# Router logits per token tile, norms and rows of tiles 0 to 3 made in the mixer, one fp32 slot table, later loads

## The chip, the core and the metric

The kernel runs on one core of a Trainium2 chip. The metric is the device time of one execution in microseconds (us). The core's engines run side by side, each through its own list of instructions, and wait for each other on semaphores: PE (TensorE) multiplies matrices, DVE (VectorE), ACT (ScalarE) and POOL (GpSimd) work on rows, SP (SyncE) issues most DMAs. PEld is PE's load of the standing operand.

## What is computed

A decoder trunk of two layers on 1024 tokens of width 1024, all float32. Cut to what matters here:

```python
for l in range(2):
    h = rms_norm(x, attn_norm[l])
    proj = h @ w_in[l]                       # GLA, gMLP and conv columns
    x = x + concat([gla, gmlp, conv]) @ w_out[l]
    h = rms_norm(x, ffn_norm[l])             # rows h, gathered by the experts
    g_logits = h @ w_rg + b_rg               # 4 groups
    e_logits = h @ w_re + b_re               # 32 experts
    # top-1 group, top-2 experts in it; slot table: which token stands in which
    # of 51 blocks of 128 slots, sorted by expert
    x = x + sum over both picks of weight * (silu(xb @ w_gate[e]) * (xb @ w_up[e])) @ w_down[e]
out = rms_norm(x, final_norm)
```

## The kernel before

X stays in SBUF as 8 token tiles of 128 tokens (j = 0 to 7). Each layer L has three phases, with a wait of all engines between: mixer, route, experts. A last phase does the final norm.

**Mixer.** Two halves of 512 tokens (tiles 0 to 3, then 4 to 7). In each, PE goes through 72 weight chunks in fixed order, eight (k = 0 to 7) of each group: gk_u, qk, v, g, vg, conv0, conv1, out0, out1, so conv0 is chunks 40 to 47. A chunk is loaded by SP into a ring of 4 (load n waits until POOL has done chunk n - 4), rounded by ACT into `w_hi` (L605; ring of 5: it waits until PE has used chunk n - 5), subtracted by POOL into `w_lo` (`split`, L374), and then multiplied by PE (L586) in three products per tile. `high_to(half, group, k)` emits ACT's w_hi up to that chunk. Between them stand ACT's copies of finished banks (`tile_out`, L643), and for the next half's norm `square` (L133, a square with its sum; four in the middle of half 0, tiles 4 to 7, after the v tile_outs). POOL turns sums into reciprocal roots: `row_rstds` (L138, then a pow, L139) before the split of (vg, 4), hr (L396) before (conv0, 4), gr (L400) before (conv0, 6). DVE runs the GLA recurrence, and in L1 first adds the experts' outputs YT of layer 0 to X (`add_experts`, L146); those of tiles 4 to 7 (two STTs each) stand right after the low parts of h. SP issues the rows of tiles 4 to 7 together, at n = 3.

**Route.** ACT squares all 8 tiles (L1101), DVE scales the sums (L1189), POOL takes the pow (L1086) into rs. PE transposes X tile by tile (`x_transpose`, L1125, ring of three bank pairs), DVE and ACT copy to XT (L1186, L1105), DVE folds the norm's gain into the router weights w_rg (L1192, after the router's loads). The logits (`logits_of`, L1132) hold w_rg (36 columns) standing and move 512 tokens of XT; ACT copies them to LT (L1111), PE transposes them back (L1147), and DVE multiplies by rs into LG (L1200), from which it goes on to the choice of group and experts (L1202, L1214, L1206 and on). The rows h that the experts gather are made in between: DVE makes five (`Hr`, L1197), ACT and POOL three (L1108, L1090), SP stores all eight. DVE's order is written out: the five Hr rows stand ahead of LG.

The slot table: `hot_b` (L1279) marks a pair's block among 51, `hot_v` holds hot_b times the token in the tile (L1283, DVE) and times the tile number (L1092, POOL), `hot_p` (L1286, two halves) marks the place in the block, all bf16; PE adds 16 products of hot_p and hot_v's 102 columns (L1167), and DVE joins both numbers (L1291 to L1298).

**Experts.** 51 blocks; for each, ACT rounds weights into high parts (L1464), DVE subtracts low parts (L1526), PE multiplies. In the last block ACT and DVE split w_down (dn_hi, dn_lo, two units each) after the hidden rows' high part (hbT_hi, L1492) and low part (L1557), and PE's y products (L1624 to L1626) follow.

Of the kernel before, what the change touches and what calls it, by code (L numbers as in the profile page):

```python
# [21 lines left out]
BF16 = mybir.dt.bfloat16  # L22
I32 = mybir.dt.int32
ALU = mybir.AluOpType
# [25 lines left out]
def build(nc, x, attn_norm, w_in, w_gk_up, b_gk, gla_norm, gmlp_norm, w_spatial, b_spatial, w_conv,  # L50
# [22 lines left out]
    with ExitStack() as whole:  # L73
# [18 lines left out]
        q_map = sb("q_map", [P, NT, TOP_K])  # L92
# [4 lines left out]
        halo = sb("halo", [P, 2, CONV_K - 1])  # L97
        Wtok = sb("Wtok", [P, NT, TOP_K])
# [32 lines left out]
        def square_row(out, j, sumsq):  # L131

            nc.scalar.activation(out, X[:, j, :], ACT.Square, accum_out=row_ss[:, j:j + 1]).then_inc(sumsq, 1)  # L133

        def row_rstds(pool, link, tiles, sumsq, rstd_ready):

            pool.wait_ge(sumsq, tiles.stop)
            link(nc.gpsimd.tensor_scalar(row_ss[:, tiles], row_ss[:, tiles], 1.0 / D, EPS, ALU.mult, ALU.add))  # L138
            nc.gpsimd.tensor_tensor(row_rstd[:, tiles], row_ss[:, tiles], minus_half[:, tiles],  # L139
                                    ALU.pow).then_inc(rstd_ready, tiles.stop - tiles.start)  # L140
# [16 lines left out]
        def constants(g, link):  # L157
# [20 lines left out]
            link(g.iota(q_map[:], pattern=[[1, NT], [NT, TOP_K]], base=0, channel_multiplier=0,  # L178
# [3 lines left out]
        def mixer(L):  # L182
            with ExitStack() as ctx:
# [42 lines left out]

                sems = []
# [29 lines left out]
                const_ready = sem("const_ready")  # L257
                added, sumsq, rstd_ready, pool_step = sem("added"), sem("sumsq"), sem("rstd_ready"), sem("pool_step")
# [65 lines left out]
                def mixer(block):  # L324
                    @block.sync
                    def _(sp):
# [12 lines left out]
                        for n, (name, kind, k, ncols) in enumerate(chunks * HALVES):  # L339
# [6 lines left out]
                            if n == RAW - 1:  # L346
# [14 lines left out]
                                for j in range(HT_, NT):  # L361
                                    load_rows(j)

                    @block.gpsimd
                    def _(pool):
# [16 lines left out]
                        for i in range(HT_):  # L382
                            row_rstds(pool, link, slice(i, i + 1), sumsq, rstd_ready)
# [209 lines left out]
                    def _(act):  # L593
# [51 lines left out]
                        for half in range(HALVES):  # L645
                            high_to(half, "qk", 2)
# [11 lines left out]
                            high_to(half, "v", 2)  # L658
                            for j in range(4):
# [15 lines left out]
                            if half + 1 < HALVES:  # L675
                                for i in range(HT_):
                                    act.wait_ge(sumsq, (half + 1) * HT_ + i)
# [1052 lines left out]
```

## Time and profile before

| what | value |
|---|---|
| median of three runs (1650.72 to 1653.18) | 1652.49 us |
| the profiled execution's own time | 1650.34 us |
| its span, first to last instruction | 1648.5 us |
| PE busy | 1481.6 us, 90% of the span |
| DVE, ACT, POOL busy | 62%, 53%, 39% |
| mean granted clock of PE | 0.954 of 2.4 GHz |

By the timeline, L0's mixer takes 0 to 412 us, its route phase 412.6 to 462, its experts to 792; L1's phases take 798 to 1216, to 1267 and to 1598; the final norm the rest. The span starts at 0 of the timeline; about 1.8 us of the execution lie outside it. Where PE is busy without a gap, another engine's saving changes nothing; where PE waits, the timeline names in brackets how long the engine sat idle and who released it.

### The profile page before, as it was taken

The page shows a single profiled execution, that of the slowest core. Times are in us where ns is not written, and L with a number is a line of the kernel's source. Part 1 is how long each engine was busy: PE and PEld are TensorE (multiplying, and loading weights), DVE is VectorE, ACT ScalarE, POOL GpSimd, SP SyncE. Part 2 cuts the span into 40 slices and gives each one's busy share as a digit, 9 for nine tenths or more (in the row PEclk, how much of TensorE's full clock was granted, in tenths as well). Part 3 has the DMA queues.
Part 4 walks back from the last instruction along what each step waited for, and adds up shares of the span by engine and source line. Part 5 has one row for each costly group of instructions (what it writes and reads, how often), then busy time and mean ns, then how long its engine had stood idle before and what let it go on. Part 6 is the DMA issues. An engine that isn't in the chain of part 4 may idle for free. (4 is left out here: it accounts for less than half of the span.)

```text
span 1648.5 us, 23335 instructions
## 1 busy us (share of the span) xinstructions
PE 1481.6 (90%) x7558; PEld 1187.6 (72%) x7558; DVE 1020.8 (62%) x1444; ACT 881.0 (53%) x1395; POOL 642.7 (39%) x501
## 2 busy tenths in 40 slices
PE   7999999999669999999399999999993999999970
PEld 6877887777358887778387878878761788777750
DVE  2326321361879999999462442224448899999957
ACT  6623444331458788877363343523342788787842
POOL 5536345353323332222274544525522234322313
PEclk9999999999879999999699999999996999999985
DMA  6323233231579999997632232313335999999937
GB/s 210 84 51 93 69 91 90 55 87 58 200 271 354 379 380 373 359 371 272 243 112 68 63 107 73 98 53 76 104 110 187 340 361 364 367 374 378 371 132 307
DMA packets 139760, 335.31 MB, mean 203 GB/s; under 512 B 28176, under 2 KB 61232, under 8 KB 131504
## 3 DMA queue, kind: packets, MB, share of 16 engines
q1 hardware_dynamic: 118960, 294.56, 51.4%
q0 software_dynamic: 19008, 33.60, 5.5%
q10 hardware_dynamic: 1728, 6.29, 1.0%
q8 instruction: 40, 0.66, 0.2%
q14 instruction: 24, 0.20, 0.0%
HBM read 323.88 MB, written 46.14 MB: 224 GB/s over the span
## 5 line engine op out<-in xcount | busy, mean ns | idle before, releaser
L374 POOL TENSOR_TENSOR w_lo<-w_raw,w_hi 128x512 fp32r<-128x512 f32 (+3 forms) x288 | 354.4, 1247 | 389.8 <-ACT w_hi L605 389.8
L1526 DVE TENSOR_TENSOR gu_lo<-R_gu,gu_hi 128x1024 fp32r<-128x1024 f32 x256 | 298.5, 1218 | 18.8 <-ACT gu_hi L1464 18.8
L1464 ACT ACTIVATE gu_hi<-R_gu 128x1024 fp32r<-128x1024 f32 x256 | 253.4, 1054 | 79.6 <-DMA R_gu<-in_w_up_dram 44.0
L605 ACT ACTIVATE w_hi<-w_raw 128x512 fp32r<-128x512 f32 (+3 forms) x288 | 154.9, 559 | 198.7 <-PE bank L586 174.6
L1397 POOL DMA_INDIRECT XB<-h_rows,idx_in x68 | 108.3, 1592 | 286.7 <-PE bank L1585 260.2
L1595 PE MATMUL bank<-gu_hi,xT_hi 128*128 128x512 f32 x512 | 207.8, 406 | 12.1 <-DVE xT_lo L1532 11.8
L1597 PE MATMUL bank<-gu_hi,xT_lo 128*128 128x512 f32 x512 | 201.6, 394 | 0.0
L1596 PE MATMUL bank<-gu_lo,xT_hi 128*128 128x512 f32 x512 | 201.0, 393 | 0.0
L586 PE MATMUL bank<-w_hi,hT_hi 128*128 128x512 f32 (+2 forms) x512 | 179.2, 350 | 2.1 <-DVE hT_lo L752 1.0
L586 PE MATMUL bank<-w_hi,hT_lo 128*128 128x512 f32 (+2 forms) x512 | 173.0, 338 | 0.0
L586 PE MATMUL bank<-w_lo,hT_hi 128*128 128x512 f32 (+2 forms) x512 | 173.0, 338 | 0.0
L1422 POOL DMA_INDIRECT y_rows<-YB,idx_out x64 | 94.3, 1474 | 189.1 <-DVE YB L1573 176.3
L1526 DVE TENSOR_TENSOR dn_lo<-R_dn,dn_hi 128x1024 fp32r<-128x1024 f32 x128 | 151.4, 1224 | 8.7 <-ACT dn_hi L1464 8.4
L586 PE MATMUL bank<-hT_hi,w_hi 128*128 128x512 f32 x320 | 128.4, 401 | 0.2 <-POOL w_lo L374 0.2
L1464 ACT ACTIVATE dn_hi<-R_dn 128x1024 fp32r<-128x1024 f32 x128 | 128.5, 1059 | 0.0
L1595 PEld LDWEIGHTS bank<-gu_hi,xT_hi 128*128 128x128 f32 x512 | 97.0, 189 | 40.5 <-issue 18.4
L586 PE MATMUL bank<-hT_hi,w_lo 128*128 128x512 f32 x320 | 125.0, 391 | 0.0
L586 PE MATMUL bank<-hT_lo,w_hi 128*128 128x512 f32 x320 | 124.8, 390 | 0.0
L815 DVE COPY_PREDICATED PT<-causal,bank 128x256 f32<-128x256 int32 x32 | 12.5, 446 | 161.4 <-PE bank L471 161.4
L1624 PE MATMUL bank<-dn_hi,hbT_hi 128*128 128x512 f32 x256 | 106.7, 417 | 6.1 <-DVE dn_lo L1526 6.1
L1597 PEld LDWEIGHTS bank<-gu_hi,xT_lo 128*128 128x128 f32 x512 | 96.9, 189 | 21.1
L586 PEld LDWEIGHTS bank<-w_hi,hT_hi 128*128 128x128 f32 x512 | 96.5, 189 | 20.4 <-issue 5.5
(238 smaller groups left out, 2856.8 us busy)
## 6 DMA issues: line engine op xcount, KB each, us to landing
R_gu<-in_w_gate_dram SPq DMA_DIRECT2D x128, 512.0 KB, 6.4
R_gu<-in_w_up_dram SPq DMA_DIRECT2D x128, 512.0 KB, 14.6
R_dn<-in_w_down_dram SPq DMA_DIRECT2D x64, 1024.0 KB, 13.8
w_raw<-in_w_in_dram SPq DMA_DIRECT2D x96, 256.0 KB, 2.7
w_raw<-in_w_out_dram SPq DMA_DIRECT2D x64, 256.0 KB, 2.7
w_raw<-in_w_in_dram SPq DMA_DIRECT2D x64, 192.0 KB, 2.5
YT<-y_rows SPq DMA_DIRECT2D x20, 512.0 KB, 10.7
h_rows<-Hr SPq DMA_DIRECT2D x16, 512.0 KB, 2.8
```

What stands on the lines that cost most here:

```text
L374: g.tensor_tensor(w_lo[:, n % SPLIT, 0:ncols], raw, hi.bitcast(F32), ALU.subtract).then_inc(w_lo_ready, 1)
L586: ins = mm(dst, a, b, start=(kk == 0 and m == 0), stop=(kk == KT - 1 and m == 2))
L605: a(w_hi[:, n % SPLIT, 0:ncols], w_raw[:, n % RAW, 0:ncols], ACT.Copy).then_inc(w_hi_ready, 1)
L815: v.copy_predicated(out=PT[:].rearrange("p (a b) c -> p b a c", b=2)[:, b], mask=causal2, data=banks[6 + b][:, 0:2 * P].rearrange("p (a c) ...
L1397: g.indirect_dma_start(out=XB[s][:], out_offset=None, in_=h_dram[:, :], in_offset=bass.IndirectOffsetOnAxis(ap=idx_in[s][:, 0:1], axis=0), ...
L1422: g.indirect_dma_start(out=y_dram[:, :], out_offset=bass.IndirectOffsetOnAxis(ap=idx_out[s][:, 0:1], axis=0), in_=YB[s][:], in_offset=None ...
L1464: a(hi, raw, ACT.Copy).then_inc(unit_hi[u], 1)
L1526: v.tensor_tensor(lo, raw, hi.bitcast(F32), ALU.subtract).then_inc(unit_lo[u], 1)
L1595: mm(bk_gu[s][:], xT_hi[:, k, :], gu_hi[s][:, k, :], start=first, stop=False)
L1596: mm(bk_gu[s][:], xT_hi[:, k, :], gu_lo[s][:, k, :], start=False, stop=False)
L1597: ins = mm(bk_gu[s][:], xT_lo[:, k, :], gu_hi[s][:, k, :], start=False, stop=last)
L1624: mm(bk_y[o][:], hbT_hi[:, m, :], dn_hi[:, m, cols], start=first, stop=False)
```

## The change

1. **Route.** `logits_of(j)` now works on one token tile: the 128 x 128 tile of XT stands, w_rg's 36 columns move, and the result has the tokens as rows, in one bank, so LT and the transposes back go. ACT and DVE each copy one half of every XT tile. The logits of tile j - 3 stand behind the transposes of tile j.
2. **Rows.** Sums, roots and rows h of tiles 0 to 3 are made in half 1 of the mixer: ACT's four squares between the w_hi of gk_u (out VG), `row_rstds` of POOL before the split of (qk, 0), four STTs of DVE at the start of the half into O, Q and VG, with the gain in K; SP loads the gain at chunk 72 and stores the rows behind loads of v. ACT waits for the stores before the qk tile_outs, which write Q. The route phase keeps tiles 4 to 7: four squares, four scales of ACT, four products of POOL, four stores; DVE makes no Hr row.
3. **Slot table.** All in fp32 and one number: hot_v is hot_b times the row number plus one, one product of 128 x 816 on DVE; 16 products with 51 columns; one op less behind them.
4. **Later loads and norms.** In half 0, SP issues the rows of tiles 4 to 7 at chunks 8, 10, 12, 14. In L1, add_experts for them stands in the GLA loop of half 0, one tile after each state update. ACT's four squares of tiles 4 to 7 come after the vg tile_outs (out Z), POOL's row_rstds before (conv0, 7), and DVE waits for the squares before conv(0).
5. **Last expert block.** Its dn_hi and dn_lo splits come one block earlier, behind silu and hidden.

```diff
 # mixer, SP
-                                for j in range(HT_, NT):
-                                    load_rows(j)
+                            i = n - NCHUNK - 2 * KT
+                            if 0 <= i < HT_:
+                                sp.wait_ge(row_ready, i + 1)
+                                sp.dma_start(h_dram[i * P:(i + 1) * P, :], row_buf[i]).then_inc(rows_stored, 16)
+                            late = n - 2 * RAW
+                            if late >= 0 and late % 2 == 0 and late // 2 < HT_:
+                                load_rows(HT_ + late // 2)
 # mixer, POOL
-                            if (half, name, k) == (0, "vg", 4):
-                                row_rstds(pool, link, slice(HT_, NT), sumsq, rstd_ready)
+                            if (half, name, k) == (0, "conv0", 7):
+                                pool.wait_ge(sumsq, NT)
+                                row_rstds(link, slice(HT_, NT), rstd_ready)
+                            if (half, name, k) == (1, "qk", 0):
+                                pool.wait_ge(ffn_sumsq, HT_)
+                                row_rstds(link, slice(0, HT_), ffn_rstd_ready, ffn_ss, ffn_rstd)
 # mixer, ACT
+                            if half:
+                                for i in range(HT_):
+                                    high_to(half, "gk_u", 3 + i)
...
+                                    square_row(flat_of(VG), i, ffn_sumsq, ffn_ss)
...
+                            if half:
+                                act.wait_ge(rows_stored, 16 * HT_)
 # mixer, DVE
+                                for i in range(HT_):
+                                    v.scalar_tensor_tensor(out=row_buf[i], in0=X[:, i, :], scalar=ffn_rstd[:, i:i + 1],
+                                                           in1=row_gain, op0=ALU.mult, op1=ALU.mult).then_inc(row_ready, 1)
...
+                                if L and half == 0:
+                                    add_experts(dve, link, YT[HT_ + i], HT_ + i, x_loaded[HT_ + i], added)
 # route, PE
-                                ins = mm(bk_log[h][0:NLOG, :], w_rg[:, k, :], XT[:, k, h * BANK:(h + 1) * BANK],
+                                ins = mm(bk_log[:, j * NLOG:(j + 1) * NLOG], XT[:, k, j * P:(j + 1) * P], w_rg[:, k, :],
 # route, DVE
-                        for j in range(ROWS_DVE):
-                            v.scalar_tensor_tensor(out=Hr[:, j, :], in0=X[:, j, :], scalar=rs[:, j:j + 1],
-                                                   in1=gain[:], op0=ALU.mult, op1=ALU.mult).then_inc(row_dve, 1)
-                        dve.wait_ge(logits_tr, 1)
+                        dve.wait_ge(logits, NT)
...
+                        v.tensor_tensor(hot_v[:], hot_b[:], row_no[:].rearrange("p j k -> p (j k)").unsqueeze(2)
+                                        .broadcast_to([P, NQ, NCOL]), ALU.mult).then_inc(hot_v_ready, 1)
 # experts, ACT (DVE alike, with low)
-                            for u in range(GU_UNITS, UNITS):
-                                high(u, s, i + 1, b + 1)
+                            if next_ahead:
+                                for u in range(GU_UNITS, UNITS):
+                                    high(u, s, i + 1, b + 1)
...
+                            if next_ahead and not second_ahead:
+                                for u in range(GU_UNITS, UNITS):
+                                    high(u, 1 - s, i + 1, b + 2)
```

Three places show what moved. A row is the line, the operation, what it writes and reads, its shape and how often it stands there in a row.

ACT in half 0 of L0's mixer, from the copies of the GLA output O to the first conv tile_out (SQ), before and after:

```order
L605 ACTIVATE w_hi<-w_raw 128x384 x3
L683 ACTIVATE O<-bank 128x2x128 x2
L605 ACTIVATE w_hi<-w_raw 128x384
L643 ACT_TABLE_LOAD
L643 ACTIVATE VG<-bank 128x256 x4
L605 ACTIVATE w_hi<-w_raw 128x384 x7
L643 ACTIVATE SQ<-bank 128x512
```

```order
L626 ACTIVATE w_hi<-w_raw 128x384 x3
L709 ACTIVATE O<-bank 128x2x128 x2
L626 ACTIVATE w_hi<-w_raw 128x384
L664 ACT_TABLE_LOAD
L664 ACTIVATE VG<-bank 128x256 x4
L135 ACTIVATE Z,row_ss<-X 128x1024 x4
L626 ACTIVATE w_hi<-w_raw 128x384 x7
L664 ACTIVATE SQ<-bank 128x512
```

The squares of tiles 4 to 7 now stand between the vg tile_outs and seven w_hi, of which the first two are conv0's k = 4 and 5.

POOL in the same half, from the first vg splits to the last of out0 and out1, before and after (hr and gr are the roots for the GLA heads and the gMLP gate):

```order
L374 TENSOR_TENSOR w_lo<-w_raw,w_hi 128x256 x4
L138 TENSOR_SCALAR row_ss<-row_ss 128x4
L139 TENSOR_TENSOR row_rstd<-row_ss,minus_half 128x4
L374 TENSOR_TENSOR w_lo<-w_raw,w_hi 128x256 x4
L374 TENSOR_TENSOR w_lo<-w_raw,w_hi 128x384 x4
L396 TENSOR_TENSOR hr<-hs,minus_half 128x16
L374 TENSOR_TENSOR w_lo<-w_raw,w_hi 128x384 x2
L400 TENSOR_TENSOR gr<-gs,minus_half 128x16
L374 TENSOR_TENSOR w_lo<-w_raw,w_hi 128x384 x10
L374 TENSOR_TENSOR w_lo<-w_raw,w_hi 128x512 x16
```

```order
L390 TENSOR_TENSOR w_lo<-w_raw,w_hi 128x256 x8
L390 TENSOR_TENSOR w_lo<-w_raw,w_hi 128x384 x4
L417 TENSOR_TENSOR hr<-hs,minus_half 128x16
L390 TENSOR_TENSOR w_lo<-w_raw,w_hi 128x384 x2
L421 TENSOR_TENSOR gr<-gs,minus_half 128x16
L390 TENSOR_TENSOR w_lo<-w_raw,w_hi 128x384
L139 TENSOR_SCALAR row_ss<-row_ss 128x4
L140 TENSOR_TENSOR row_rstd<-row_ss,minus_half 128x4
L390 TENSOR_TENSOR w_lo<-w_raw,w_hi 128x384 x9
L390 TENSOR_TENSOR w_lo<-w_raw,w_hi 128x512 x16
```

The pair of row_ss and row_rstd moved behind gr, ahead of conv0's last split.

ACT in L0's route phase, before and after:

```order
L1101 ACTIVATE sq,ss<-X 128x1024 x8
L1105 ACTIVATE XT<-bank 128x4x128 x4
L1108 ACTIVATE Hr<-X,rs 128x1024 x3
L1111 ACTIVATE LT<-bank 36x512 x2
L1113 ACT_TABLE_LOAD
L1113 ACTIVATE g_ex<-hot 128x32
L1115 ACTIVATE e_dif<-e_dif 128x8
```

```order
L135 ACTIVATE sq,ffn_ss<-X 128x1024
L1131 ACTIVATE XT<-bank 128x4x128
L135 ACTIVATE sq,ffn_ss<-X 128x1024
L1131 ACTIVATE XT<-bank 128x4x128
L135 ACTIVATE sq,ffn_ss<-X 128x1024
L1131 ACTIVATE XT<-bank 128x4x128
L135 ACTIVATE sq,ffn_ss<-X 128x1024
L1131 ACTIVATE XT<-bank 128x4x128 x5
L1135 ACTIVATE Hr<-X,ffn_rstd 128x1024 x4
L1137 ACT_TABLE_LOAD
L1137 ACTIVATE g_ex<-hot 128x32
L1139 ACTIVATE e_dif<-e_dif 128x8
```

Four squares are gone, the rest alternate with XT copies, of which there are eight, and a fourth Hr scale stands there for POOL's fourth product.

## Rows read from the trace of the kernel before

**Rows 1.** Windows view, router: PE, PEld, DVE, ACT, POOL busy, clock, DMA share, GB/s
```profile
439.50:462.00 22.50, 3.42 (x27) 2.43 (x27) 18.46 (x60) 0.44 (x2) 1.55 (x1) 0.52 0.56 205
```
**Rows 2.** Timeline (start us, us, ...) of DVE, SP; then a load to landing
```profile
419.21 0.45 DVE L1192 TENSOR_TENSOR w_rg<-w_rt,ffn_gain_col 128x288 f32<-128x288 f32 x1
...
427.23 12.37 DVE L1197 SCALAR_TENSOR_TENSOR Hr<-X,rs,ffn_gain 128x1024 f32<-128x1024 f32 x5
439.52 0.45 DVE L1200 TENSOR_TENSOR LG<-bank,rs 128x288 f32<-128x288 f32 x1
...
440.83 0.18 DVE L1206 TENSOR_TENSOR eq<-LG,m 128x32 f32<-128x32 f32 x1
...
415.14 0.43 SPq L1064 DMA_DIRECT2D b_rt<-in_b_router_expert_dram  x1
...
b_rt<-in_b_router_expert_dram SPq DMA_DIRECT2D x1, 16.0 KB, 4.0
```
**Rows 3.** Timeline of PE, then of its weight loads (PEld), router of L0
```profile
426.51 10.49 PE L1132 MATMUL bank<-XT,w_rg 128*36 128x512 f32 x24
...
437.68 0.32 PEld L1147 LDWEIGHTS bank<-ident,LT 36*128 36x128 f32 x4 [0.42 <-ACT LT L1111]
...
418.86 0.14 PEld L1125 LDWEIGHTS bank<-ident,X 128*128 128x128 f32 x1
...
420.91 0.86 PEld L1125 LDWEIGHTS bank<-ident,X 128*128 128x128 f32 x8 [0.71 <-DVE XT L1186]
```
**Rows 4.** Summaries of lines L1197 and L1090 (min/median/max ns); ACT timeline, L1108
```profile
L1197 DVE SCALAR_TENSOR_TENSOR Hr<-X,rs,ffn_gain x10: 1271/3358/3419, 427.2 to 1243.6; 128x1024 f32<-128x1024 f32 x10
...
L1090 POOL TENSOR_TENSOR Hr<-Hr,ffn_gain x6: 2356/3320/3323, 428.4 to 1239.2; 128x1024 f32<-128x1024 f32 x6
...
427.12 3.21 ACT L1108 ACTIVATE Hr<-X,rs 128x1024 f32<-128x1024 f32 x3
```
**Rows 5.** Timeline of DVE, then of PE, slot table of L0
```profile
453.49 1.01 DVE L1279 TENSOR_TENSOR hot_b<-iota_b,high 128x816 bf16<-128x816 bf16 x1
454.53 1.82 DVE L1283 TENSOR_SCALAR hot_v<-hot_b,tok 128x816 bf16<-128x816 bf16 x1
...
457.63 0.84 PE L1167 MATMUL bank<-hot_v,hot_p 128*128 128x102 bf16 x8 [7.31 <-DVE hot_p L1286]
458.68 0.86 PE L1167 MATMUL bank<-hot_v,hot_p 128*128 128x102 bf16 x8 [0.21 <-DVE hot_p L1286]
```
**Rows 6.** Timeline of ACT, then of POOL, second half of L0's mixer half 0
```profile
76.78 1.05 ACT L133 ACTIVATE VG<-X 128x1024 f32<-128x1024 f32 x1
...
81.38 1.14 ACT L605 ACTIVATE w_hi<-w_raw 128x512 fp32r<-128x512 f32 x2
...
130.74 0.96 ACT L605 ACTIVATE w_hi<-w_raw 128x384 fp32r<-128x384 f32 x2
133.22 0.53 ACT L605 ACTIVATE w_hi<-w_raw 128x384 fp32r<-128x384 f32 x1 [1.52 <-PE bank L586]
...
139.34 0.53 ACT L605 ACTIVATE w_hi<-w_raw 128x384 fp32r<-128x384 f32 x1 [1.51 <-PE bank L586]
...
111.64 1.02 POOL L139 TENSOR_TENSOR row_rstd<-row_ss,minus_half 128x4 f32<-128x4 f32 x1 [0.15 <-POOL row_ss L138]
...
135.13 3.35 POOL L400 TENSOR_TENSOR gr<-gs,minus_half 128x16 f32<-128x16 f32 x1
138.45 5.76 POOL L374 TENSOR_TENSOR w_lo<-w_raw,w_hi 128x384 fp32r<-128x384 f32 x5
```
**Rows 7.** Timeline of DVE, then of POOL, start of L1
```profile
828.70 15.98 DVE L146 SCALAR_TENSOR_TENSOR X<-YT,Wtok,X 128x1024 f32<-128x1024 f32 x8
...
828.24 18.82 POOL L374 TENSOR_TENSOR w_lo<-w_raw,w_hi 128x272 fp32r<-128x272 f32 x10 [0.70 <-ACT w_hi L605]
```
**Rows 8.** Timeline of DVE, start of L0's mixer half 1
```profile
237.46 1.54 DVE L775 TENSOR_SCALAR Z<-bank,gk_bias 128x512 f32<-128x512 f32 x2 [21.12 <-PE bank L450]
```
**Rows 9.** Timeline of PE, last expert block of L0
```profile
787.77 0.47 PE L1624 MATMUL bank<-dn_hi,hbT_hi 128*128 128x512 f32 x1 [3.03 <-DVE dn_lo L1526]
```

More of the change, by code:

```diff
@@ L129, in chain, with square_row, row_rstds @@
             return link
[L131 to L139, printed above, removed]
+        def square_row(out, j, sumsq, ss=row_ss):
+            nc.scalar.activation(out, X[:, j, :], ACT.Square, accum_out=ss[:, j:j + 1]).then_inc(sumsq, 1)
+        def row_rstds(link, tiles, rstd_ready, ss=row_ss, rstd=row_rstd):
+            link(nc.gpsimd.tensor_scalar(ss[:, tiles], ss[:, tiles], 1.0 / D, EPS, ALU.mult, ALU.add))
+            nc.gpsimd.tensor_tensor(rstd[:, tiles], ss[:, tiles], minus_half[:, tiles],
                                     ALU.pow).then_inc(rstd_ready, tiles.stop - tiles.start)
@@ L674, in _ @@
                                 tile_out(half, V[:, i, :], "v", i, ACT.Copy)
-                            if half + 1 < HALVES:
-                                for i in range(HT_):
-                                    act.wait_ge(sumsq, (half + 1) * HT_ + i)
-                                    square(half + 1, i, VG[:].rearrange("p i c -> p (i c)"))
                             def o_out(i):
@@ L1098, in _ @@
                         for j in range(NT):
-                            if j:
-                                act.wait_ge(sumsq, j)
-                            a(sq[:], X[:, j, :], ACT.Square, accum_out=ss[:, j:j + 1]).then_inc(sumsq, 1)
-                        for j in range(ON_DVE, NT):
+                            if j < HT_:
+                                if j:
+                                    act.wait_ge(sumsq, j)
+                                square_row(sq[:], HT_ + j, sumsq, ss)
                             act.wait_ge(x_tr, j + 1)
@@ L1105, in _ @@
                             a(dst, src, ACT.Copy).then_inc(xT_act, 1)
-                        act.wait_ge(rstd_ready, 1)
-                        for j in range(ROWS_DVE, NT):
-                            a(Hr[:, j, :], X[:, j, :], ACT.Copy, scale=rs[:, j:j + 1]).then_inc(row_scaled, 1)
-                        for h in range(HALVES):
-                            act.wait_ge(logits, h + 1)
-                            a(LT[:, h * BANK:(h + 1) * BANK], bk_log[h][0:NLOG, :], ACT.Copy).then_inc(logits_out, 1)
+                        act.wait_ge(rstd_ready, HT_)
+                        for i in range(HT_):
+                            j = HT_ + i
+                            a(Hr[:, i, :], X[:, j, :], ACT.Copy, scale=rs[:, j:j + 1]).then_inc(row_scaled, 1)
                         act.wait_ge(g_dif_ready, 1)
@@ L1166, in _ @@
                                 pe.wait_ge(hot_ready, q // (NQ // 2) + 1)
[L1167 to L1168 removed]
+                            ins = mm(bk_slot[:, 0:NCOL], hot_p[:, q, :], hot_v[:, q, :], start=(q == 0), stop=(q == NQ - 1))
                         ins.then_inc(tabled, 1)
@@ L1569, in body @@
                                 hidden(1 - s, b + 2)
+                            if next_ahead and not second_ahead:
+                                for u in range(GU_UNITS, UNITS):
+                                    low(u, 1 - s, b + 2)
                             if second_ahead:
```

162 lines of the change are left out of this document (77 added, 85 removed).

## The prediction

> **What bounds the kernel now.** I read the page first: PE is busy for 90% of the span, so a change can only pay in the few stretches in which PE stands still, and costs something wherever it makes PE wait. The windows view of the second half of L0's router has PE busy 3.42 of 22.50 us, DVE 18.46, at a granted clock of 0.52 [rows 1]. So the route phase is a chain on DVE and the rest of the kernel is PE's. The timeline gives the start of that chain: DVE scales five rows from 427.23 for 12.37 us, and only then, at 439.52, takes the logits (LG, L1200) [rows 2], although PE ended its last matmuls of them at 437.0 and the transposes back at 438.0 [rows 3]. The five rows bind LG; PE's matmuls are 1.5 us behind. Last come the timelines of ACT and POOL ahead of conv0, where the change puts new work before PE's weights.
>
> **1. Router logits and rows (twice).** Gone from DVE: five rows, 12.37 us. Gone from PE: 32 records of 0.44 us (10.49 / 24) and eight transposes back; from ACT: four squares and two LT copies. Added: 64 matmuls, 128 records, each with 128 columns of weights to load and 36 to move. Their price is between two rows: a record with 36 rows standing starts every 0.061 us ((0.32 - 0.14) / 3), and one of a transpose, 128 columns moved, every 0.10 us ((0.86 - 0.14) / 7) [rows 3]; 0.14 us is what a single load lasts there. 36 moved columns are nearest to the former: 16 x 0.061 = 0.98 us a tile, 1.6 at the other end. The start is set by w_ready: the last router load is issued at 415.14 and lands 4.0 us later, at 419.1, and the w_rg product (0.45) follows [rows 2], so PE goes on at 419.7. Then four more tiles of transposes (4 x 0.87 = 3.5) and eight of logits (7.8) end at 431.0; PE stood idle just before and may get the lower clock for a while, which I price at 1.5 us: LG at 432.5, 7.0 us earlier, and 436 at the dear end.
> That gain is mostly not collected. POOL now multiplies four rows by the gain where it had three, and no longer under DVE's rows but under the logit chain. DVE and POOL take turns there by whole instructions: the row of L1197 goes from 1271 ns alone to a median of 3358, that of L1090 from 2356 to 3320, so each waits while the other's instruction runs [rows 4]; the same at the start of L1, where eight STTs of DVE take 15.98 us, 2.0 each, against ten splits of POOL [rows 7]. POOL's first product started at 428.4, 1.3 us behind ACT's first scale at 427.12 [rows 4]. The last tile's transposes end near 428 now (three tiles of logits stand between), its copy is estimated at 0.7, so ACT scales from 428.7, POOL starts at about 430 and its four products of 2.36 us last until 439.5 to 440. Each op of DVE with both sources in SBUF (L1202, L1214, L1206) must let one product pass, 3 x 2.4 us: DVE is at L1206 at about 440.0, where it was at 440.83 [rows 2]. Gain 0.8 us a layer, between -1.0 (dear records) and 1.7; without the turns it would be 7.0.
> The Trainium skill, "SBUF — State Buffer", section "Terms", says that the two engines share a port pair whose lock is exclusive and is held for the full instruction, the loser being fully blocked. By that rule the sum stands as I have it; by plain sharing it would be that of rival B.
>
> **2. fp32 slot table (twice).** Removed: POOL's product and DVE's slower one. hot_v took 1.82 us (it shared its time with POOL's product) and becomes one product like L1279, 1.01: -0.8 [rows 5]. One short STT behind the table goes, -0.2 (L1206 with a like size lasts 0.18 [rows 2]). PE had 16 bf16 records in two groups, the second done at 459.54. Now they are 32 fp32 records of 128 weights and 51 columns; at the clock of 0.52 [rows 1] the 0.061 us of rows 3 become 0.12, and 32 x 0.12 = 3.8 us, where the two groups took 1.9 us (457.63 to 459.54) [rows 5]. The first hot_p releases them as before, so +1.9 to 2.1. Sum -0.8 - 0.2 + 2.0 = +1.0 a layer, range -0.9 (records at full clock) to +3.8 (0.21 us each, twice the 0.105 of the bf16 ones in rows 5).
> A rule that speaks for the dear end is in "TensorE: Matmul & The Clock Gate", section "Weight-path perf modes — Fast Weight Load (FWL) and DoubleRow": the fast load of weights is for 128 columns of a type other than FP32, so the table would lose it. The trace has no fp32 record of this size at the lower clock; by the rule the layer's term would be near 3.8 and the total 5.6 us higher, 1663.
>
> **3. Norm and rows of tiles 0 to 3 in half 1.** ACT's four squares (1.18 each, 76.78 to 81.38 [rows 6]) stand between gk_u splits of 272 columns, early in half 1, where ACT mostly waits for PE; POOL adds 1.4 us before its qk splits; DVE's four STTs fall in its idle stretch before 237.46 (21.12 us of it) [rows 8] and take turns with POOL, 4 x 2.0 = 8 us at the rate of rows 7: covered. ACT's wait for the stored rows before the qk tile_outs stands ahead of w_hi chunks; I expect the fourth store to land within half a us of when ACT is there, so 0, at most +1. In the route phase this takes away what part 1 counted.
>
> **4. Half 0 of the mixer (twice).** Four squares leave a stretch in which PE never waited for them (the w_hi behind them, 81.38, is early) and land between the vg tile_outs and the w_hi of conv0's chunks 44 and 45. PE's beat there is read from ACT: w_hi of a chunk waits for the chunk five back, and these waits end at 133.22 and so on to 139.34, every 2.04 us [rows 6], so PE begins chunk 44 (conv0, k = 4) at 137.3, 45 at 139.3, 46 at 141.4, 47 at 143.4. Before, w_hi 44 started at 130.74, and POOL's gr pow (135.13, 3.35 us) and the splits from 138.45 (5.76 for five) had chunk 46 at 139.6: 1.8 us to spare. Now four squares, 4.7 us, put w_hi 44 at 135.45, w_lo 44 at 137.4 and 45 at 139.0, gr pow ends at 142.5, and chunk 46 is there at 143.5: PE waits 2.0 us. Then POOL has row_ss and the pow of 1.02 us (1.4 with the scaling ahead of it, an estimate; moved here from 111.64, where PE had its chunks in time) before chunk 47: another 0.4. What follows in conv1 finds PE later and is covered. **+2.5 us a layer**, from 0.9 (squares half hidden) to 3.5. Nothing is won where they left.
>
> **5. Start of L1 (once).** The eight STTs of YT leave 828.70 to 844.68 [rows 7], where they and POOL's splits of 272 columns held each other up, 1.88 us a split. PE needs a gk_u chunk about as often, so I estimate that it lost 0.6 us there, between 0 and 1: -0.6. They go in pairs behind the state updates of half 0, where DVE waits for PE again and again, so they cost nothing, at most +0.5. L0's later X loads: 0.
>
> **6. Last expert block (twice).** PE waited 3.03 us for dn_lo at 787.77 [rows 9]. The two splits come a block earlier, but behind the silu and ahead of the y copies, which then hold back hbT_hi and hbT_lo. The same four splits and two copies have to end before the first matmul, only in another order: I estimate a start at about 787.9. +0.15, range -0.5 to +0.5.
>
> **Sum** against the profiled execution, 1650.34: 2 x 2.5 (part 4) - 0.6 (5) - 2 x 0.8 (1) + 2 x 1.0 (2) + 2 x 0.15 (6) = +5.1, 1655.4. The median of the runs lies 2.15 above that execution: 1657.5.
>
> **Rivals.** A is the sum. **B, DVE isn't held by POOL's products**: LG chain ops are short and slip between; LG at 432.5 counts in full, 6.2 us more a layer, 12.4 in all: 1645 (1641 to 1649). For it: the chain's first op reads PSUM. Against it: rows 4, where no L1197 beside a product escaped. It turns the sign once DVE is at L1206 by about 435.8, 4.2 us a layer before my 440. **C, the squares are hidden** because the rings are fuller than I count: part 4 gives 0, 1652.5 (1650 to 1654.5). For it: 1.8 us to spare. Against it: 4.7 us of squares. **D, the stall in conv0 costs clock too**, and the wait for the stored rows bites: PE idles, is granted the lower clock as in the route phase (0.52 [rows 1]), and both together cost 2.5 to 4 us more a layer: 1662 to 1665. That the change doesn't do what it says is excluded by the order of its instructions.
>
> **Chances.** A 0.48, B 0.22, C 0.20, D 0.08, 0.02 for the rest. The bounds of a verdict: 0.2% is 3.3 us, about the least that a measurement tells from no change, so faster is below 1649.2, slower above 1655.8. A, with its own range of 1650 to 1663, gives slower 0.36, same 0.09, faster 0.03; B faster 0.20, same 0.02; C slower 0.03, same 0.13, faster 0.04; D slower 0.08; the rest is split. Slower 0.48, same 0.24, faster 0.28. The range reaches over B and A and leaves out D and the edge of B: 1644 to 1662.
>
> **What the new profile would show.** Part 1: LG at 432 to 433 and L1206's counterpart at 440; rival B has it at 434. Part 2: 32 records of PE within 4 us, at 0.12 each. Part 4: in the chunks 46 and 47 idle time of PE released by POOL w_lo, about 2.4 us, and none there in C. Part 5: gk_u in L1 at L0's pace. Part 6: PE idle before the last y matmuls still about 3 us. The forecast is wrong if LG's chain runs free, or if ACT gets to the squares before 129.6.

## The result and the profile after

The changed kernel takes 1691.9 us, the median of four runs (1685.75 to 1697.3), against 1652.47 before: a ratio of 1.0236, 95% interval 1.0206 to 1.0266, slower by 39 us. The prediction had said slower, but by 5 us, to 1657.5, with 1662 as the upper end. The profiled execution took 1697.3 us with a span of 1695.5, 47.0 more than before, and a mean granted clock of 0.932.

Where the 47 us are, by the start of the same work in both traces (us behind the kernel before):

| place | L0 | L1 |
|---|---|---|
| start of route phase (PE's first transposes) | 2.8 | 25.8 |
| LG | 16.8 | 39.7 |
| first gathered tokens on PE | 20.9 | 43.8 |
| start of next phase (PE's first transposes there) | 23.4 | 46.9 (end) |

So each route phase gives about 18 us (14.0 up to LG, 4.1 from there), the mixers 2.8 and 2.4, the experts 2.5 and 3.1. PE's timeline of L0's route phase:

```profile
418.82 1.07 PE L1149 MATMUL bank<-ident,X 128*128 128x128 f32 x8 [0.59 <-DVE XT L1200]
...
423.12 2.78 PE L1156 MATMUL bank<-w_rg,XT 128*128 128x36 f32 x16 [3.23 <-DVE w_rg L1203]
425.70 1.95 PE L1149 MATMUL bank<-ident,X 128*128 128x128 f32 x8
427.44 3.47 PE L1156 MATMUL bank<-w_rg,XT 128*128 128x36 f32 x16
...
442.48 13.71 PE L1156 MATMUL bank<-w_rg,XT 128*128 128x36 f32 x64
...
473.62 7.04 PE L1185 MATMUL bank<-hot_v,hot_p 128*128 128x51 f32 x32 [6.51 <-DVE hot_p L1292]
```

A record is one entry of PE in the trace, and an fp32 matmul here has two (128 records for the 64 matmuls of a layer). Sixteen records of logits take 3.27 us (from 427.44 to the next transposes at 430.71), or 0.205 each, eight transposes 1.74 where they took 0.87 before, and PE isn't idle from 423.12 to 456. The windows view of this stretch has PE busy 32.88 of 33 us and its load engine too, at a granted clock of 0.52:

```profile
423.00:456.00 33.00, 32.88 (x160) 32.88 (x160) 3.43 (x6) 7.82 (x9) 9.32 (x4) 0.52 0.40 163
```

DVE waits for PE most of that time (it is busy for 3.43 us). LG comes at 456.30 where it came at 439.52 [rows 2], and the chain behind it isn't slowed, as POOL's products (444.50 to 453.82) are over:

```profile
456.30 0.46 DVE L1207 TENSOR_TENSOR LG<-bank,ffn_rstd 128x288 f32<-128x288 f32 x1 [12.88 <-PE bank L1156]
456.79 0.46 DVE L1209 TENSOR_TENSOR LG<-LG,b_rt 128x288 f32<-128x288 f32 x1
...
457.61 0.18 DVE L1213 TENSOR_TENSOR eq<-LG,m 128x32 f32<-128x32 f32 x1
...
444.50 9.32 POOL L1119 TENSOR_TENSOR Hr<-Hr,ffn_gain 128x1024 f32<-128x1024 f32 x4 [21.86 <-ACT Hr L1135]
```

The summaries of two lines whose weights are 128 x 128 fp32 tiles, logits (L1156) and slot table (L1185), have as columns min/median/max ns of one:

```profile
L1156 PEld LDWEIGHTS bank<-w_rg,XT x256: 186/333/337, 423.1 to 1283.9; 128*128 128x128 f32 x128
...
L1185 PEld LDWEIGHTS bank<-hot_v,hot_p x64: 286/333/333, 473.6 to 1308.3; 128*128 128x128 f32 x64
```

A load lasts 333 ns at the median in both; they overlap, so that one starts every 0.21 us (13.71 us for 64 in the logits and 7.04 for 32 in the table, with 0.4 for the last one to end). The table took 1.9 us in all before [rows 5].

In half 0 of the mixer, PE waits for w_lo of chunk 46, where the prediction has it. The timelines of PE, ACT and POOL, to set beside rows 6:

```profile
143.36 0.50 PE L607 MATMUL bank<-hT_hi,w_hi 128*128 128x512 f32 x1 [1.33 <-POOL w_lo L390]
...
131.12 1.08 ACT L135 ACTIVATE Z<-X 128x1024 f32<-128x1024 f32 x1
...
135.74 1.75 ACT L626 ACTIVATE w_hi<-w_raw 128x384 fp32r<-128x384 f32 x4
...
136.32 2.70 POOL L390 TENSOR_TENSOR w_lo<-w_raw,w_hi 128x384 fp32r<-128x384 f32 x2 [3.26 <-ACT w_hi L626]
138.99 3.36 POOL L421 TENSOR_TENSOR gr<-gs,minus_half 128x16 f32<-128x16 f32 x1
142.32 0.99 POOL L390 TENSOR_TENSOR w_lo<-w_raw,w_hi 128x384 fp32r<-128x384 f32 x1
...
143.74 1.01 POOL L140 TENSOR_TENSOR row_rstd<-row_ss,minus_half 128x4 f32<-128x4 f32 x1 [0.15 <-POOL row_ss L139]
```

In half 1 (against rows 8) the four rows stand in DVE's idle time, and ACT waits for the stores until 253.19, which PE doesn't feel: it is 2.75 us behind the kernel before at the start of half 1 and 2.8 at its end. In the last expert block (against rows 9) PE's wait is 0.14 us longer:

```profile
225.71 4.53 DVE L803 SCALAR_TENSOR_TENSOR O<-X,ffn_rstd,K 128x1024 f32<-128x1024 f32 x2 [6.18 <-POOL ffn_rstd L140]
...
253.19 1.09 ACT L664 ACTIVATE Q<-bank 128x512 f32<-128x512 f32 x2 [3.11 <-DMA h_rows<-VG]
...
810.87 0.79 PE L1636 MATMUL bank<-dn_hi,hbT_hi 128*128 128x512 f32 x1 [3.17 <-DVE hbT_lo L1565]
```

### The profile page after: what moved, and what is told of

It reads as the page before. It is cut to its first block and busy times, and to the rows that moved or that the text cites. A ratio compares the mean times of both kernels' runs of the same rounds, so it can differ in the third digit from the quotient of the medians.

```text
span 1695.5 us, 23795 instructions
## 1 busy us (share of the span) xinstructions
PE 1526.0 (90%) x7766; PEld 1251.5 (74%) x7766; DVE 1000.5 (59%) x1428; ACT 884.1 (52%) x1401; POOL 636.7 (38%) x507
## 5 line engine op out<-in xcount | busy, mean ns | idle before, releaser
L1426 POOL DMA_INDIRECT y_rows<-YB,idx_out x64 | 90.6, 1415 | 195.7 <-DVE YB L1585 189.6
L1608 PEld LDWEIGHTS bank<-gu_lo,xT_hi 128*128 128x128 f32 x512 | 97.4, 190 | 18.6
```

Source lines behind the costliest of these rows:

```text
L1426: g.indirect_dma_start(out=y_dram[:, :], out_offset=bass.IndirectOffsetOnAxis(ap=idx_out[s][:, 0:1], axis=0), in_=YB[s][:], in_offset=None ...
L1608: mm(bk_gu[s][:], xT_hi[:, k, :], gu_lo[s][:, k, :], start=False, stop=False)
```

## The experiments

Theory T: the loss is the logits, because a record with a 128 x 128 fp32 tile standing costs its load, whatever few columns move, and because PE's clock stays at its lower level (1.2 of 2.4 GHz) through them. The rivals: POOL's products hold DVE's chain (my forecast's own mechanism), or the losses lie in the table, half 0 and the tail. Each ratio is to runs of the kernel before on the same chip (medians 1652.3 to 1653.1 us). Three chips were used, one for a to d, one for e, e2, h and i, one for j to m, so kernels of different groups are better compared by their ratios. Like the changed kernel, all have ACT and DVE copy one half of every XT tile each, e and e2 too.

| kernel | median us | ratio to before, 95% |
|---|---|---|
| a: changed, logits of before | 1666.2 | 1.0074 (1.0049 to 1.0099) |
| b: changed, bf16 table of before | 1676.5 | 1.0141 (1.0120 to 1.0161) |
| c: changed, half 0 as before | 1682.1 | 1.0165 (1.0103 to 1.0227) |
| d: changed, PE's idle time filled | 1678.3 | 1.0152 (1.0132 to 1.0173) |
| e: before, with early rows and early tail | 1652.7 | 0.9999 (0.9990 to 1.0009) |
| e2: before, with early rows | 1651.4 | 0.9991 (0.9982 to 1.0000) |
| h: d with 72 columns moved | 1681.9 (one run) | |
| i: d with bf16 logits | 1666.4 (one run) | |
| j: changed, logits and table of before | 1654.5 | 1.0018 (1.0007 to 1.0028) |
| k: e2 with the new logits at high clock | 1656.9 | 1.0035 (1.0023 to 1.0046) |
| l: k without POOL's products | 1654.6 | 1.0010 (0.9999 to 1.0022) |
| m: e2 with earlier copies | 1650.5 | 0.9994 (0.9983 to 1.0005) |

### Logits of before (a), and what a record costs

```diff
-ins = mm(bk_log[:, j * NLOG:(j + 1) * NLOG], XT[:, k, j * P:(j + 1) * P], w_rg[:, k, :],
+ins = mm(bk_log[h][0:NLOG, :], w_rg[:, k, :], XT[:, k, h * BANK:(h + 1) * BANK],
```

> The changed kernel with the logits of before alone put back (w_rg standing, 512 tokens moving, LT copies, transposes back); rows, slot table, later loads and tail as changed. Theory T: the loss in the route phase is the 128 loads of 128x128 fp32 weights, at 0.107 us each at the higher clock and 0.214 at the lower one. Then LG (456.30 in the changed kernel) comes at about 441, some 15 us earlier in each layer: about 1664 us. Rival R: the four POOL products hold DVE's chain as I predicted; then LG comes early but its followers wait, and L1206's counterpart stays behind 446: 1672 or more.

Measured 1666.2: 25.7 us less, and 29.9 between the profiled executions (1697.3 and 1667.4). The timelines of DVE and POOL in L0:

```profile
442.96 0.46 DVE L1218 TENSOR_TENSOR LG<-bank,ffn_rstd 128x288 f32<-128x288 f32 x1 [10.92 <-PE bank L1176]
...
433.12 9.29 POOL L1121 TENSOR_TENSOR Hr<-Hr,ffn_gain 128x1024 f32<-128x1024 f32 x4 [10.01 <-ACT Hr L1137]
```

LG came 13.3 us earlier than in the changed kernel, against 15 expected: this kernel's route phase started 0.5 us later, and the first eight records of the logits took 4.87 us where they took 3.62 in L1 and in the kernel before, with a granted clock of 0.75 from 425 to 431. POOL's products were over by then and held nothing. T stands; R isn't what made this result.

### PE's idle time filled (d), and more columns moved (h)

d gives PE eight unused matmuls where it waited for w_rg:

```diff
 if j == 3:
+    for _ in range(8):
+        mm(banks[5][:], ident[:], X[:, 0, 0:BANK], start=True, stop=True)
     pe.wait_ge(w_ready, 1)
```

> The changed kernel with eight more fp32 matmuls of 512 columns (into a free bank, not used) on PE between the fourth tile's transposes and the wait for w_rg, where PE sat idle 3.2 us. Theory I: that idle time is what lowers PE's clock; then the clock stays at its higher level through the logits, a tile's 16 records take 1.7 us instead of 3.4, and LG comes 12 to 16 us earlier in each layer: about 1663 us. Rival L: weight loads with 36 columns moved between them lower the clock by themselves, after the first tile or two; then LG moves by less than 4 us and the time stays above 1683 us.

Measured 1678.3, 13.6 us less. The timelines of PE and DVE in d's L0:

```profile
426.53 1.87 PE L1156 MATMUL bank<-w_rg,XT 128*128 128x36 f32 x16
428.24 1.07 PE L1149 MATMUL bank<-ident,X 128*128 128x128 f32 x8
...
436.99 10.21 PE L1156 MATMUL bank<-w_rg,XT 128*128 128x36 f32 x64
...
447.31 0.46 DVE L1209 TENSOR_TENSOR LG<-bank,ffn_rstd 128x288 f32<-128x288 f32 x1 [9.43 <-PE bank L1156]
447.80 0.77 DVE L1211 TENSOR_TENSOR LG<-LG,b_rt 128x288 f32<-128x288 f32 x1
```

With no idle time before them, 16 records take 1.71 us and the transposes 0.90: 0.107 us a record, about half of the 0.205 of the changed kernel. LG comes 9.0 us earlier, not 12 to 16, for two reasons: the eight matmuls ran 3.4 us past the wait, and the last 64 records took 10.21 us, not 6.8, as the clock fell during them. So both theories had a part: without the idle time the clock was at its higher level at the start, and it still fell while loads with 36 columns between them ran. h goes after the second. It differs from d in the 72 columns that are moved instead of 36:

```diff
-ins = mm(bk_log[:, j * NLOG:(j + 1) * NLOG], XT[:, k, j * P:(j + 1) * P], w_rg[:, k, :],
+ins = mm(bk_log[:, j * NLOG:(j + 2) * NLOG], XT[:, k, j * P:(j + 1) * P],
+         w_rg[:, k:k + 2, :].rearrange("p k e -> p (k e)"),
```

> d_fill with 72 columns moved in each logits matmul instead of 36 (the second 36 are the next k's weights and are overwritten or never read). If the load of the 128x128 fp32 tile of XT sets the price, a record stays at 0.107 us at the higher clock and LG stays at 447; if the moved columns set it, 0.107 becomes up to 0.2 and LG comes 8 or more us later.

A record costs 0.109 us with 72 columns, so the number of moved columns doesn't set its price between 36 and 72; that the load sets it is what is left, and argued. And the last 64 took 7.26 us, so that with twice the columns LG came 2.6 us earlier (444.70), where the expectation had it unchanged. The windows view (PE busy is the second number, the granted clock the third from the end) of d:

```profile
437.00:441.00 4.00, 4.00 (x38) 4.00 (x37) 0.69 (x1) 3.81 (x5) 2.03 (x1) 0.98 0.01 4
441.00:447.00 6.00, 6.00 (x30) 6.00 (x29) 0.00 (x0) 2.22 (x2) 6.00 (x4) 0.50 0.47 190
```

The same of h:

```profile
437.00:441.00 4.00, 4.00 (x39) 4.00 (x37) 0.69 (x1) 3.48 (x4) 1.69 (x1) 1.00 0.01 4
441.00:447.00 6.00, 3.59 (x33) 3.44 (x31) 2.19 (x4) 2.56 (x3) 6.00 (x4) 0.89 0.43 175
```

From 441 to 444.5 both kernels run nothing but logits on PE; the granted clock is 0.50 in d and 1.00 in h. In k and l, which move 72 columns too, it is 1.00 through the logits of both layers (17.91 of 18.00 us busy in k's L0); in all four stretches that began at the higher level with 36 columns (d in both layers, b and c in L1) the last 64 records took 9.06 to 10.82 us and not 7.26.

The single run of h (1681.9) is no faster than d, because the 2.6 us didn't get past DVE. POOL's four products last from 439.31 to 448.79 there, and two ops of DVE behind LG are held:

```profile
445.19 1.40 DVE L1213 TENSOR_TENSOR LG<-LG,b_rt 128x288 f32<-128x288 f32 x1
...
446.85 1.99 DVE L1225 TENSOR_TENSOR hot<-LG,m 128x32 f32<-128x32 f32 x1
```

hot_v came at 462.47 in h and at 462.65 in d. More on these products below.

The same two levels appear in kernels in which nothing fills the wait, and the lower one where PE had stood longer: in b, L0's logits begin after 2.25 us of idle time and run at 3.28 us a tile, L1's after 1.33 us, and their first four tiles run at 1.71 (the first line of a timeline of PE in b's L1):

```profile
1248.31 1.97 PE L1161 MATMUL bank<-w_rg,XT 128*128 128x36 f32 x16 [1.33 <-DVE w_rg L1210]
```

c does the same (3.38 and 1.41 us); the profiled changed kernel has 3.23 and 2.19 and is at the lower level in both layers. The idle time wasn't varied by itself, so a limit can't be read from these. The four runs of the changed kernel fall into 1685.75 and 1686.58, and 1697.23 and 1697.3; one layer at the higher clock is worth up to 13.9 us by b (LG 27.5 us behind the route phase's start in L1, 41.4 in L0), so this is the likely reason. The mean granted clocks agree (0.937 and 0.938 against 0.932 twice), but the two lower runs weren't profiled.

### Logits in bf16 (i)

```diff
-w_rg = local("w_rg", [P, KT, NLOG])
+w_rg = local("w_rg", [P, KT, NLOG], BF16)
-XT = local("XT", [P, KT, SEQ])
+XT = local("XT", [P, KT, SEQ], BF16)
```

> d_fill with XT and w_rg in bf16 (the routing is then made from rounded logits, so the experts chosen differ for some tokens). If what costs is the load of fp32 tiles, two to a matmul, 8 records of about 0.06 us make a tile in 0.5 us and the logits end within 2 us of the last transpose: LG at about 437. Then also POOL's four products (from about 433) lie beside DVE's chain behind LG: if DVE and POOL take turns by whole instructions there, L1211 and the following ops of two SBUF sources take 1.5 to 3 us each until POOL is done, and hardly anything of the earlier LG is left at hot_v; if not, hot_v comes 10 us earlier than in d_fill (462.65).

PE does a tile in 0.20 us (eight records of 0.026), where fp32 took 1.71, and LG comes at 433.09. This is the one run in which DVE's chain lies beside all of POOL's products, and it shows the forecast's mechanism. The timelines of PE, DVE and POOL:

```profile
427.13 0.36 PE L1156 MATMUL bank<-w_rg,XT 128*128 128x36 bf16 x8
427.33 1.07 PE L1149 MATMUL bank<-ident,X 128*128 128x128 f32 x8
...
433.09 0.46 DVE L1209 TENSOR_TENSOR LG<-bank,ffn_rstd 128x288 f32<-128x288 f32 x1 [0.61 <-PE bank L1156]
433.58 2.65 DVE L1211 TENSOR_TENSOR LG<-LG,b_rt 128x288 f32<-128x288 f32 x1
...
436.49 2.00 DVE L1223 TENSOR_TENSOR hot<-LG,m 128x32 f32<-128x32 f32 x1
438.40 2.37 DVE L1215 TENSOR_TENSOR eq<-LG,m 128x32 f32<-128x32 f32 x1
440.81 2.26 DVE L1216 TENSOR_TENSOR eq<-eq,iota_i 128x32 f32<-128x32 f32 x1
...
433.56 9.46 POOL L1119 TENSOR_TENSOR Hr<-Hr,ffn_gain 128x1024 f32<-128x1024 f32 x4 [11.03 <-ACT Hr L1135]
```

The counterpart of L1202 of the kernel before (L1211, the bias) lasts 2.65 us, the ops of 32 columns 2.00, 2.37 and 2.26, where each takes 0.2 to 0.46 alone; the reduce between them keeps its 0.19. The last of them ends at 443.07, just behind POOL at 443.02. The Trainium skill's "SBUF — State Buffer", section "Terms", has the port pair of the two engines held for the full instruction, with the loser fully blocked: these rows agree, with ops of 2.00 to 2.65 us against products of 2.36. Expected from taking turns: "hardly anything of the earlier LG is left at hot_v"; hot_v came at 456.38, still 6.3 us before d's, because LG came 14.2 earlier and the chain from LG to hot_v took 7.9 us longer than d's.

### The new logits at their best (k), and without POOL's products (l)

k is e2 with the new logits, three filling matmuls and 72 columns; l leaves out POOL's products:

```diff
-    g.tensor_tensor(Hr[:, i, :], Hr[:, i, :], gain[:], ALU.mult).then_inc(row_pool, 1)
+    pool.sem_inc(row_pool, 1)
```

> e2_rows_oldtail (1651.4) with the new logits at their best: three extra matmuls where PE sat idle, and 72 columns moved in each logits matmul, with which the clock stayed at its higher level to the end. LG should come at about 437, 1 us earlier than in e2_rows_oldtail. Theory: POOL's four products then lie beside DVE's chain and hold four of its ops, so the chain is past them only at about 442 to 443, 2 to 3 us later than in e2_rows_oldtail in each layer: 1656 us. Rival: nothing is held and it ties with e2_rows_oldtail or beats it by 2 us.

> k_logits_high_clock without POOL's four products of Hr and the gain (the rows of tiles 4 to 7 go out without the gain, so the output differs). If these products are what holds the chain, L1215's counterpart (eq<-LG,m) comes about 1.4 us behind LG, and the run is some 5 us a layer faster than k_logits_high_clock: 1648 us or less. If not, the two agree within 1 us.

In k, LG came at 438.16 and in e2 at 438.12 (counted from the start of the route phase, 25.5 us against 25.8 in L0 and 25.1 against 24.5 in L1): even at the higher clock throughout, 128 records with fp32 tiles standing are no faster than 32 with 512 columns moved and the way back. Two ops behind it were held. The timelines of DVE of e2, then of DVE and POOL of k:

```profile
438.12 0.46 DVE L1224 TENSOR_TENSOR LG<-bank,ffn_rstd 128x288 f32<-128x288 f32 x1 [10.92 <-PE bank L1180]
...
438.16 0.46 DVE L1217 TENSOR_TENSOR LG<-bank,ffn_rstd 128x288 f32<-128x288 f32 x1 [6.48 <-PE bank L1160]
438.66 1.41 DVE L1219 TENSOR_TENSOR LG<-LG,b_rt 128x288 f32<-128x288 f32 x1
...
440.32 1.99 DVE L1231 TENSOR_TENSOR hot<-LG,m 128x32 f32<-128x32 f32 x1
442.24 0.18 DVE L1223 TENSOR_TENSOR eq<-LG,m 128x32 f32<-128x32 f32 x1
...
432.77 9.50 POOL L1120 TENSOR_TENSOR Hr<-Hr,ffn_gain 128x1024 f32<-128x1024 f32 x4 [12.87 <-ACT Hr L1139]
```

DVE of l:

```profile
438.43 0.46 DVE L1217 TENSOR_TENSOR LG<-bank,ffn_rstd 128x288 f32<-128x288 f32 x1 [6.49 <-PE bank L1160]
438.92 0.46 DVE L1219 TENSOR_TENSOR LG<-LG,b_rt 128x288 f32<-128x288 f32 x1
...
439.64 0.19 DVE L1231 TENSOR_TENSOR hot<-LG,m 128x32 f32<-128x32 f32 x1
439.75 0.18 DVE L1223 TENSOR_TENSOR eq<-LG,m 128x32 f32<-128x32 f32 x1
```

From LG to the op on eq it is 4.08 us in k and 1.32 in l: 2.8 us a layer for the products. Of these 5.5 us the medians show 2.3 (1656.9 to 1654.6). k took what was expected (1656), but l missed its 1648 and is not below e2 (1651.4): with an earlier start, its experts took 308.1 us from first to last block in L0 and 307.1 in L1, k's 306.6 and 305.5; more on this below.

### Table and half 0 (b, c, j)

> The changed kernel with the bf16 slot table of before put back alone. Theory T: 32 fp32 records of 0.22 us (7.04 us) go back to 16 of 0.105: 5.1 us less on PE, 0.8 more for DVE's hot_v and 0.2 for the extra short op, so 4 us less in each layer, 8 in all: about 1684 us. Rival: the table is hidden behind the row stores or the gathers, then within 2 us of the changed kernel.

b measured 15.4 us less, twice the expectation, but its L1 had the clock at the higher level for the first half of the logits (above), so it doesn't isolate the table. j, with the old logits, does:

> The changed kernel with the logits and the slot table of before, everything else as changed (half 0's order, later loads, rows in half 1, tail). Against a_logits_old (1666.2) it gives the table alone, at a clock that the logits no longer disturb: 32 records of 0.22 us back to 16 of 0.105, 4 us a layer: 1658 us. Against e_rows_only (1652.7) it gives half 0's new order alone: 2.3 us in L0 and 1.8 in L1, so 1657. If the two sums disagree by more than 3 us a term is missing.

a minus j is 11.6 us (1666.2 to 1654.5) for the table in two layers. By the traces, from LG to the first gathered tokens it is 32.2 us in a and 28.0 in j's L0: 4.2 a layer, 8.4 in all, as expected. By the ratios the difference is 9.3 us, and the interval of a alone is 4 us to either side, so the rest may be noise; 1.35 us of it are a's logits in L0, partly at the lower clock. j minus e is 1.8 us (1654.5 to 1652.7) for half 0's order and later loads, against 4.1 expected, but 3.1 by the ratios, as the two ran on different chips.

> The changed kernel with the later loads and norms undone: rows of tiles 4 to 7 issued at n = 3, add_experts and the four squares in their old places, row_rstds before (vg, 4). Theory: PE's wait of 1.33 us before chunk 47 goes and half 0 ends 2.3 us earlier in each layer, while L1's start gets 0.6 us slower: 4 to 4.5 us less, about 1687.5 us. Rival: the 1.33 us at 143 us only moves to another chunk, less than 1.5 us in all.

c: 1682.1, but its four runs spread from 1668.3 to 1689.6 (the clock in the logits again), so the difference of 9.8 us says nothing on a term of 4. Its trace has no idle time at 143 us (the wait stood before chunk 46, not 47 as the expectation says) and its route phase starts at 413.73, 1.7 us before that of the changed kernel.

### Early rows alone (e, e2, m)

> The kernel before with two parts of the change alone: norms and rows of tiles 0 to 3 made in half 1 of the mixer (DVE makes no Hr row in the route phase, POOL makes four), and the last expert block's splits one block earlier. Logits, slot table, loads and squares of half 0 are those of before. Theory: LG is then bound by PE's transposes back, which ended at 438.0, so it comes 1.2 to 1.5 us earlier in each layer, and POOL's four products (428.5 to 438) are over by then: 1649.5 us. Rival: a fuller first bank of work or the experts' loads take the 3 us back: 1652 us.

> The same as e_rows_only with the last expert block's splits as before, so the rows of tiles 0 to 3 are the one part of the change that is left. If the tail costs what I estimated (0.15 us a layer) the two agree within 1 us. Rival: the earlier splits of dn hold up the block before the last or the loads behind it and are the reason why the experts' phase took 2 us more in the changed kernel (from the first gather's transposes to the last: 304.9 us before, 306.9 after): then this one is 3 to 4 us faster than e_rows_only.

e ties with before (0.9999), as the rival had it and not the theory (1649.5); e2 is 0.1% below it (0.9991, with 1.0000 at the end of the interval). LG came at 438.12 in e2, 1.4 us earlier than before, as expected, and POOL's products were no obstacle. The early tail costs 1.3 us between the medians of e and e2, with overlapping intervals. m puts ACT's squares behind its copies:

> e2_rows_oldtail with two things moved in the route phase: ACT makes its four squares after the copies of XT tiles 0 to 6 instead of between them, and DVE multiplies w_rg after the copy of tile 6 instead of tile 2, so neither holds up PE's transposes. PE's transposes of seven tiles end near 418.5 and the logits start at 419.8 (the router's loads land at 419.1) instead of 421.8: LG at 436, 2 us earlier, and POOL's products are over by about 437. Theory: 1.5 to 2 us a layer, about 1648 us. Rival: PE's clock or POOL's products take it back: 1651.

1650.5, ratio 0.9994 to its own runs of before: no gain over e2 that can be told. PE started the logits at 421.47 and not at 419.8, as DVE reached w_rg only at 420.97, and LG came 1.0 us earlier in L0 counted from the phase's start, and 0.3 later in L1. None of these versions beats the kernel before beyond doubt.

The traces share one thing that I didn't test: whatever the start, the last expert block of L0 begins at 772.3 (before), 773.1 (e2), 773.9 (m), 774.5 (l), 775.4 (e), 775.5 (k) and 775.9 (j), with starts from 465.8 to 468.9 that don't order them. The time from first to last block in L0 is 304.9 us in the one profile of before and between 306.6 and 309.3 in the thirteen others. In L1 it is 305.8 before and between 305.5 (k) and 308.9 (h) in the others, so there the kernel before is no exception. With one profile of each kernel, a part of this may be scatter between executions. Why gains of 1 to 3 us in the route phase fade there stays open.

## Why the prediction was wrong

LG was forecast 7.0 us earlier than before (432.5) and came 14.0 later, counted from the start of the route phase: 21.0 us a layer. Two terms of part 1 make it up: the price of a record (5.8 us) and, larger, the clock (14.5); PE's start at w_ready adds 0.6.

**Part 1, the price of a record.** This is the first step that failed. It took the row of L1147's loads, 36 rows high, as the nearest for a full fp32 tile, on the ground that 36 columns are moved, and got 0.061 us. Measured at the higher clock was 0.107 with 36 columns and 0.109 with 72, so eight tiles cost 13.7 us and not 7.8. The other row that I had named, the transposes at 0.10, comes near that number, but a load lasts less there than in the logits. The trace before has loads of 128 x 128 fp32 tiles in products too, which the prediction doesn't use. Summaries of L1147 and L1125 before (min/median/max ns), the costliest line of PE's loads before (count, busy us, mean ns of one), then the logits in d:

```profile
L1147 PEld LDWEIGHTS bank<-ident,LT x16: 134/138/141, 436.9 to 1243.1; 36*128 36x128 f32 x16
...
L1125 PEld LDWEIGHTS bank<-ident,X x128: 137/141/226, 412.6 to 1231.4; 128*128 128x128 f32 x128
...
L1596 PEld LDWEIGHTS bank<-gu_lo,xT_hi 128*128 128x128 f32 x512 | 97.1, 190 | 18.4
...
L1156 PEld LDWEIGHTS bank<-w_rg,XT x256: 190/192/338, 426.1 to 1266.9; 128*128 128x128 f32 x128
```

So both rows of transposes have loads of 0.14 us, and the products and the logits of 0.19. At 0.107 a record the gain was gone even at the higher clock (k against e2: LG 438.16 and 438.12).

**Part 1, the clock.** This is the second step that failed, and the larger one. I allowed 1.5 us for it and called it "for a while". It stayed down for all 33 us: 3.28 us a tile and not 1.71, and each of four sets of transposes 0.87 more, with PE busy at 32.88 of 33. That is 16.0 us. My dear end, LG at 436, wouldn't have held either: it left out the 1.5 us, with which its own terms give 437.5. Two things could have warned: the idle time before w_ready in the plan (four tiles of transposes from 412.60 at 0.87 us each end near 416, and PE goes on at 419.7), and that the old form moved 512 columns per load.

**Part 1, taking turns with POOL.** Right as a mechanism (i, k and l: 2.0 to 2.65 us an op, 2.8 us a layer in k) and without effect in the changed kernel, as LG came 2.5 us behind the last product. So the 6.2 us a layer that the sum took back for it were not lost here. Rival B, that the short ops slip between the products, is refuted by i, k and l.

**Part 2.** Sized +1.0 a layer, measured +4.1 to 4.2 from LG to the gather: 32 records at 0.22 us (7.04 us) and not at 0.12. It is the price of a record again. By the Trainium skill's "TensorE: Matmul & The Clock Gate", section "Weight-path perf modes — Fast Weight Load (FWL) and DoubleRow", the fast load is for 128 weights of a type other than FP32. The bf16 records of the same table take 0.105 at the lower clock, the fp32 ones 0.22 (two to a matmul), and in i a bf16 tile takes 0.026 us a record against 0.107. These rows agree with the rule, which I had weighed as the dear end (3.8) and not followed.

**Part 3.** Right: the rows are covered by DVE's idle time (225.71 to 234.7, before 240.22), and ACT's wait for the stores bites ACT (3.11 us, until 253.19, where half a us was expected) but not PE.

**Part 4.** Right in place and nearly in size: the first w_hi behind the squares at 135.74 (135.45), gr's end at 142.35 (142.5), chunk 46 at 143.3 (143.5). PE's one marked wait is 1.33 us where 2.0 and 0.4 were forecast, and smaller gaps stand in front of chunks 44 and 47. From the end of the GLA to half 1, PE falls 2.4 us further behind the kernel before in each layer (from 0.4 to 2.75 in L0, from 23.1 to 25.5 in L1), against 2.5 forecast, so rival C (nothing) is refuted. Rival D's clock isn't seen there: the granted clock is 1.00 from 142 to 146. By the ratios of j and e, half 0's order and the later loads cost 3.1 us in all.

**Parts 5 and 6.** PE is 23.4 us behind at L1's first transposes and 23.1 after the first chunks: 0.3 us gained, where 0.6 was forecast. e, which keeps the old order, loses 0.4 there. The wait at the tail grew from 3.03 to 3.17 us: +0.14, forecast 0.15.

**The sum.** +5.1 was forecast and 47.0 measured in the profiled execution. Of the 41.9 between them 29.6 are the logits (2 x 14.0 where -1.6 stood), 6.2 the table (2 x 4.1 where 2.0 stood), 0.8 the mixers (5.2 where 4.4 stood), and 5.3 the experts' phases beyond the 0.3 of part 6, which no term covered and which the runs left open.

## What to carry to other kernels

Price a matmul by what stands as well as by what moves: here 36 and 72 moved columns cost the same with a 128 x 128 fp32 tile standing. Let the small operand stand and the long one move, even if the result must be transposed back: in this kernel that tied with the new form at the higher clock (e2 against k) and brought LG 13.8 us earlier in L0 and 16.0 in L1 at the lower one (a against the changed kernel, from the start of the route phase). Where a stretch is loads with few columns between them, price it at the lower clock too, above all if PE stands still before it. And price a record by rows with the same tile standing in a product, before one that shares only the column count; how long a load lasts (0.19 us) isn't how far apart the records start (0.107).

## What the runs showed of the hardware that I had not expected

- PE was busy for 32.88 of 33.00 us at a granted clock of 0.52 in the changed kernel, and for 17.91 of 18.00 us at 1.00 in k. With 72 columns moved per load instead of 36 the clock was 1.00 where it had been 0.50 (441 to 444.5 us, h and d).
- Eight useless matmuls in each layer made the kernel 13.6 us faster (d), though they ran 3.4 us past the wait that they filled.
- bf16 with the same shape costs a quarter per record and needs half the records: 0.20 us a tile (i) against 1.71 (d).
